# Adding up a modulation product's partial sums: one-column matmuls per piece instead of one gathered sum and a transpose

## The chip, the cores and the metric

The kernel runs on one core of a Trainium2 chip. Its time is the device time of one execution in microseconds (us). The median of three runs of the kernel before is 3281.81 us (3280.72 to 3283.34). The core has a matrix engine (TensorE, PE in the profile; its weight loads are shown apart as PEld), VectorE (DVE), ScalarE (ACT), GpSimd (POOL) and SyncE (SP), which issues the weight transfers. All data is fp32.

## The reference, cut to what matters

The program is two transformer blocks. The second has two layers, each steered by a modulation vector, a product of two small vectors with a large matrix:

```python
c_sil = jax.nn.silu(c)            # (1, 1024)
cc_sil = jax.nn.silu(c_ctx)       # (1024,)
for layer in range(2):
    sh1, sc1, g1, sh2, sc2, g2 = split(c_sil @ mod_w[layer] + mod_b[layer], 6)
    csh1, csc1, cg1, csh2, csc2, cg2 = split(cc_sil @ mod_w[layer] + mod_b[layer], 6)
```

`mod_w[layer]` is 1024 x 6144. The modulation depends on no activation, so it can be computed beside other work.

## The kernel before, in words

Most of the time goes to matrix products written by one function, `linear` (from L1187). It takes a list of groups. A group is up to 512 output features of one product; the weights come in tiles of 512 rows by 512 columns through a ring of four slots. Four PSUM banks hold a group, and groups alternate between the banks 0 to 3 and 4 to 7. TensorE goes through the groups in order; VectorE or ScalarE moves a finished group out ("evacuates" it); TensorE starts group g only when group g - 2 has been emptied. Each call of `linear` is a block: the next one starts when all engines have left it.

The modulation is a side job of three such calls, done by `SideProduct`. The name stage is used here for them:

- Stage 1, in the first block: the gate and up projections of its feed-forward layer (15 groups), beside 8 pieces of layer 0's modulation. A piece is 512 of the 6144 columns.
- Stage 2, right behind it: the down projection (2 groups), beside the other 4 pieces of layer 0.
- Stage 3, in the second block: the gate and up projections of layer 0's feed-forward (15 groups, 512 tokens instead of 256), beside all 12 pieces of layer 1.

For each piece, GpSimd loads the weights, and VectorE (`sum_rows`, L211) multiplies eight weight tiles of 128 x 512 by a scalar of each partition and adds them up, once for each of the two vectors: 16 instructions, which leave two tiles of 128 x 512 in which only the sum over the 128 partitions is missing. VectorE does the pieces between the evacuations; a table `sums` says ahead of which group's evacuation.

The missing sum is TensorE's. Before, near the end of the last group of a stage, `add_rows` (L228) takes each of the 2n tiles as the streamed operand (512 columns) against a 128 x 32 stationary operand that has ones in one column, so that every sum lands in a row of its own of one bank; four such matmuls go to four different sets of 32 columns of the array. `move_rows` (L240) copies the bank to SBUF on VectorE, `turn_rows` (L244) transposes it in four pieces, and `finish` (L252) adds the bias in n instructions and writes the modulation. `add_rows` first waits until the group before the last is emptied, since it writes to one of its banks.

An fp32 matmul is shown in the trace as two records, each with its weight load; a transpose is shown as one.

The order of the work around the change is the order in which the code is written: TensorE's stream in `linear` (L1241 to 1302), VectorE's stream (L1311 to 1329).

Of the kernel before, what the change touches and what calls it, by code (L numbers as in the profile page):

```python
# [21 lines left out]
ALU = mybir.AluOpType  # L22
# [3 lines left out]
P = 128  # L26
# [3 lines left out]
DT = D // P  # L30
# [19 lines left out]
GROUP = 512  # L50
# [125 lines left out]
class SideProduct:  # L176


    HALF = DT // 2
    ROWS = 32  # L180

    def __init__(self, pr, layer, first, n):
        self.pr, self.first, self.n, self.layer = pr, first, n, layer
        self.w = pr.ins["mod_w_2"][layer]
        self.tiles = pr.arena.take("mod_tiles", 2, self.HALF, GROUP)
        self.sums = pr.arena.take("mod_sums", n, 2, GROUP)
        self.picks = pr.arena.take("mod_picks", 2 * self.ROWS)
        self.rows = pr.arena.take("mod_rows", GROUP)
        self.full = [pr.counted(f"mod_tile{i}_full") for i in range(2)]
        self.step = pr.counted("mod_sum_step")  # L190
        self.picked, self.added = pr.counted("mod_picks_set"), pr.counted("mod_rows_added")
        self.moved, self.turned = pr.counted("mod_rows_moved"), pr.counted("mod_rows_turned")
        self.bank = None

    def load(self, pool):
        for i in range(2 * self.n):
# [5 lines left out]
            pool.dma_start(self.tiles[:, i % 2], src).then_inc(self.full[i % 2].sem, 16)  # L202

    def set_picks(self, dve):

        nc, one = self.pr.nc, self.ROWS - 1
        nc.vector.memset(self.picks, 0.0).then_inc(self.picked.sem, 1)
        dve.wait_ge(self.picked.sem, self.picked.at(1))
        nc.vector.memset(self.picks[:, one:one + 1], 1.0).then_inc(self.picked.sem, 1)

# [17 lines left out]

    def add_rows(self, pe, bank):

        nc, one, n = self.pr.nc, self.ROWS - 1, 2 * self.n
        pe.wait_ge(self.picked.sem, self.picked.at(2))
        pe.wait_ge(self.step.sem, self.step.at(DT * self.n))
        for i in range(n):
            g, m = i % 4, i // 4
            last = nc.tensor.matmul(bank[g * self.ROWS:(g + 1) * self.ROWS, :], self.picks[:, one - m:one - m + self.ROWS],
                                    self.sums[:, i // 2, i % 2], start=m == 0, stop=m == n // 4 - 1)
        last.then_inc(self.added.sem, 1)

    def move_rows(self, dve, bank):  # L240
        dve.wait_ge(self.added.sem, self.added.at(1))
        self.pr.nc.vector.tensor_copy(self.rows, bank).then_inc(self.moved.sem, 1)

    def turn_rows(self, pe, bank):  # L244
        nc = self.pr.nc
        pe.wait_ge(self.moved.sem, self.moved.at(1))
        for j in range(4):
            last = nc.tensor.transpose(bank[:, j * P:(j + 1) * P], self.rows[:, j * P:(j + 1) * P], self.pr.tab("ident"))
        last.then_inc(self.turned.sem, 1)

    def finish(self, dve, bank):

        nc, pr, half = self.pr.nc, self.pr, self.n // 2
        dve.wait_ge(self.turned.sem, self.turned.at(1))
        mod = pr.mod[self.layer][:, 4 * self.first:4 * (self.first + self.n), :].rearrange("p (m e j) c -> p e m j c", e=2, j=4)
        bias = pr.cols(f"mod_b{self.layer}", 4 * self.n, 4 * self.first).rearrange("p (m e j) -> p e m j", e=2, j=4)
        src = bank.rearrange("p (j e c m) -> p e m j c", j=4, e=2, c=2)
        for e in range(2):
            for m in range(half):
                nc.vector.tensor_tensor(mod[:, e, m], src[:, e, m], bias[:, e, m].unsqueeze(2).to_broadcast([P, 4, 2]), ALU.add)  # L260

    def close(self):
        for f in self.full:
            f.advance(16 * self.n)
        self.step.advance(DT * self.n)
        self.picked.advance(2)
        for q in (self.added, self.moved, self.turned):
            q.advance(1)
        self.pr.arena.free("mod_tiles", "mod_sums", "mod_picks", "mod_rows")

# [842 lines left out]
class Program:  # L1113
# [73 lines left out]
    def linear(self, groups, loads=(), side=None, skip=0, tail=None):  # L1187
# [7 lines left out]
        nc = self.nc  # L1195
# [4 lines left out]
        start, ends, t = [], [], first  # L1200
        for g in groups:
            n = -(-g["rows"] // (TILE_K * P))
# [11 lines left out]
        sums = [[] for _ in groups]  # L1214
        for s in range(side.n if side else 0):
            sums[skip + s * (len(groups) - skip - 2 * full) // side.n].append(s)

        def banks(gi):
            return self.bank[4 * (gi % 2):4 * (gi % 2) + 4]
# [13 lines left out]
        def wait_emptied(eng, gi):  # L1233
            for name in groups[gi]["evac"]:
                eng.wait_ge(evs[name].sem, evs[name].at(emptied(gi, name)))
# [8 lines left out]
        with nc.Block() as block:  # L1244
# [5 lines left out]
            def _(pe):  # L1250
                for gi, g in enumerate(groups):
# [4 lines left out]
                    if gi >= 1:  # L1256
                        for norm in groups[gi - 1].get("beside", ()):
                            norm.taken(pe)
                    total = g["rows"] // P
                    passes = g.get("passes", (None,))  # L1260
                    for n_pass, tok in enumerate(passes):
                        k0 = 0
                        for i in range(start[gi], ends[gi]):
# [27 lines left out]
                            for norm in beside:  # L1291
                                if n_pass == 0 and norm.place == i - start[gi]:
                                    if gi:
                                        wait_emptied(pe, gi - 1)
                                    norm.add_up(pe, banks(gi + 1)[norm.bank])
                            if side and gi == len(groups) - 1 and i == ends[gi] - 2:
                                wait_emptied(pe, gi - 1)
                                side.add_rows(pe, banks(gi + 1)[0])
                if side:
                    side.turn_rows(pe, banks(len(groups))[1])  # L1300
                if tail:
# [8 lines left out]
            def _(dve):  # L1310
                if side:  # L1311
                    side.set_picks(dve)
                for gi, g in enumerate(groups):
                    for norm in g.get("beside", ()):
                        norm.root_and_scale(dve, banks(gi + 1)[norm.bank])
                    for s in sums[gi]:
                        side.sum_rows(dve, s)
                    if side and gi == len(groups) - 1:
                        side.move_rows(dve, banks(gi + 1)[0])
                    if "vector" in g["evac"]:  # L1320
# [5 lines left out]
                if side:  # L1326
                    side.finish(dve, banks(len(groups))[1])
                if tail:
# [397 lines left out]
    def opening(self, specs, memT):  # L1726
# [33 lines left out]
        vin, vin_odd, win, bin_ = (self.counted(n) for n in ("vectors_landed", "odd_vectors_landed", "mem_ctx_landed", "buckets_landed"))  # L1760
        raw, rawm, normed, vturned = (self.counted(n) for n in ("rows_turned", "turned_moved", "x_normed", "vectors_turned"))
        gturned, gmoved, made, linem = (self.counted(n) for n in ("gain_turned", "gain_moved", "lines_made", "lines_moved"))
# [606 lines left out]
    def experts(self, gate_column, final_gain):  # L2369
# [24 lines left out]
        logits, st, ed = self.counted("logits_ready"), self.counted("route_step"), self.counted("route_exp")  # L2394
        placed, rows, rowsm = self.counted("places_summed"), self.counted("rows_turned"), self.counted("turned_moved")
        gready, gturned, gmoved = self.counted("gated_ready"), self.counted("gated_turned"), self.counted("gated_moved")
# [419 lines left out]
```

## Time and profile before

| | |
|---|---|
| median of three runs | 3281.81 us |
| time of the profiled execution | 3281.81 us |
| its span | 3280.0 us |
| TensorE busy | 3072.0 us (94% of the span) |
| VectorE busy | 970.2 us (30%) |
| ScalarE busy | 468.7 us (14%) |
| GpSimd busy | 175.9 us (5%) |
| granted TensorE clock, mean | 0.969 of full |
| moved by the DMA engines | 560.53 MB, mean 171 GB/s |

The granted clock of TensorE has two levels, 1.0 (2.4 GHz) and 0.5 (1.2 GHz); a value between them is a stretch with both in it. The ends of TensorE's records are modelled: where they follow without a gap, the distance of their starts tells more than the duration of one. Stage 1 ends at 487.5 us of the span, stage 2 at 567.8 us, stage 3 at 1390.3 us.

### The profile page before, as it was taken

The numbers are of one execution on the slowest core, as the hardware profiler recorded it, in microseconds if no ns is written. First come the engines' busy times: TensorE is split into PE (matmuls) and PEld (weight loads), VectorE is DVE, ScalarE is ACT, GpSimd is POOL, SyncE is SP. The second block draws the span as 40 slices with busy tenths as digits, with TensorE's granted clock in tenths as the row PEclk, the third lists the DMA queues.
The fourth block names the chain that finished last, engine by engine and source line by source line (L and its number), as shares of the span: only waits on it lengthen the run. The fifth ranks groups of instructions, "written<-read, shape, count | busy, mean of one in ns | idle before, by whom it ended". The sixth has DMA issues, their size and how long they took to land. (4 is left out here: it accounts for less than half of the span.)

```text
span 3280.0 us, 36625 instructions
## 1 busy us (share of the span) xinstructions
PE 3072.0 (94%) x15125; PEld 1778.6 (54%) x15125; DVE 970.2 (30%) x1946; ACT 468.7 (14%) x993; POOL 175.9 (5%) x210
## 2 busy tenths in 40 slices
PE   8999989798898999999897886999999999999998
PEld 6578868344685644443454774444444444444444
DVE  2422775366643365300374432000000000000001
ACT  1301000231421100000233122000000010100000
POOL 0000000000340000000002410000000000000000
PEclk9999999899998999999998997999999999999999
DMA  7243766112101255321222004988888988898885
GB/s 234 88 142 129 262 208 223 64 56 84 23 3 52 90 206 175 120 71 58 94 77 54 3 1 179 299 274 295 270 296 270 298 271 296 269 300 267 277 292 168
DMA packets 291964, 560.53 MB, mean 171 GB/s; under 512 B 28240, under 2 KB 40908, under 8 KB 291834
## 3 DMA queue, kind: packets, MB, share of 16 engines
q1 hardware_dynamic: 270755, 497.71, 46.4%
q0 software_dynamic: 13856, 53.11, 4.5%
q10 hardware_dynamic: 7223, 7.85, 0.8%
q8 instruction: 97, 1.59, 0.2%
q14 instruction: 33, 0.27, 0.0%
HBM read 557.42 MB, written 1.23 MB: 170 GB/s over the span
## 5 line engine op out<-in xcount | busy, mean ns | idle before, releaser
L1276 PE MATMUL bank<-normed,weight_ring 128*128 128x256 f32 (+2 forms) x2528 | 666.5, 425 | 11.3 <-PEq L2162 7.9
L1276 PEld LDWEIGHTS bank<-normed,weight_ring 128*128 128x128 f32 x2528 | 455.5, 191 | 218.8 <-issue 179.9
L2625 PE MATMUL bank<-weight_ring,work 128*128 128x512 f32 x1024 | 449.4, 593 | 10.1 <-ACT work L2658 10.1
L2625 PE MATMUL bank<-work 128*128 128x512 f32 x768 | 337.5, 592 | 0.0
L2625 PEld LDWEIGHTS bank<-weight_ring,work 128*128 128x128 f32 x1024 | 192.0, 190 | 241.1 <-issue 241.1
L677 PE MATMUL bank<-normed,weight_ring 128*128 128x512 f32 (+1 forms) x704 | 281.7, 561 | 24.7 <-PEq L1374 24.7
L1276 PE MATMUL bank<-work,weight_ring 128*128 128x256 f32 (+2 forms) x928 | 282.1, 462 | 4.3 <-PEq L1244 4.3
L2679 DVE TENSOR_TENSOR work<-bank,work 128x512 f32<-128x512 f32 x56 | 38.8, 692 | 789.1 <-PE bank L2625 789.1
L226 DVE SCALAR_TENSOR_TENSOR work<-work,small 128x512 f32<-128x512 f32 x336 | 237.7, 749 | 29.1 <-DMA work<-in_mod_w 22.7
L2625 PEld LDWEIGHTS bank<-work 128*128 128x128 f32 x768 | 144.7, 190 | 176.0 <-issue 176.0
L1276 PEld LDWEIGHTS bank<-work,weight_ring 128*128 128x128 f32 x928 | 174.8, 191 | 107.8 <-issue 94.2
L677 PEld LDWEIGHTS bank<-normed,weight_ring 128*128 128x128 f32 x704 | 135.6, 194 | 169.7 <-issue 165.4
L2636 PE MATMUL bank<-weight_ring,work 128*128 128x512 f32 x512 | 223.7, 592 | 0.0
L2636 PE MATMUL bank<-work 128*128 128x512 f32 x384 | 167.4, 592 | 0.0
L2636 PEld LDWEIGHTS bank<-weight_ring,work 128*128 128x128 f32 x512 | 96.0, 190 | 114.8 <-issue 114.8
L2684 DVE TENSOR_TENSOR work<-bank,work 128x512 f32<-128x512 f32 x32 | 20.6, 686 | 402.6 <-PE bank L2643 402.6
L2636 PEld LDWEIGHTS bank<-work 128*128 128x128 f32 x384 | 73.0, 190 | 91.8 <-issue 91.8
L2662 ACT ACTIVATE work<-bank 128x512 f32<-128x512 f32 x56 | 33.4, 597 | 404.0 <-PE bank L2625 404.0
L2654 ACT ACTIVATE work<-bank 128x512 f32<-128x512 f32 x56 | 33.4, 597 | 348.1 <-PE bank L2605 348.1
L202 POOL DMA_DIRECT2D work<-in_mod_w x48 | 36.9, 769 | 831.2 <-DVE work L226 499.3
L1943 DVE SCALAR_TENSOR_TENSOR residual<-bank,small,residual 128x256 f32<-128x256 f32 (+1 forms) x44 | 16.9, 452 | 213.3 <-PE bank L1276 213.3
L401 PE MATMUL bank<-work 64*64 64x64 f32 x1280 | 53.0, 222 | 18.6 <-DVE work L454 8.2
(346 smaller groups left out, 2500.2 us busy)
## 6 DMA issues: line engine op xcount, KB each, us to landing
weight_ring<-in_moe_w_gate SPq DMA_DIRECT2D x64, 1024.0 KB, 5.1
weight_ring<-in_moe_w_up SPq DMA_DIRECT2D x64, 1024.0 KB, 5.1
weight_ring<-in_moe_w_down SPq DMA_DIRECT2D x64, 1024.0 KB, 5.0
work<-in_mod_w POOLq DMA_DIRECT2D x48, 1024.0 KB, 6.2
work<-in_moe_w_gate SPq DMA_DIRECT2D x48, 1024.0 KB, 5.1
work<-in_moe_w_up SPq DMA_DIRECT2D x48, 1024.0 KB, 5.1
work<-in_moe_w_down SPq DMA_DIRECT2D x48, 1024.0 KB, 5.0
weight_ring<-in_w_in SPq DMA_DIRECT2D x36, 1024.0 KB, 6.0
```

Of the source, the lines that this page charges most:

```text
L202: pool.dma_start(self.tiles[:, i % 2], src).then_inc(self.full[i % 2].sem, 16)
L226: last = nc.vector.scalar_tensor_tensor(acc, w, scale, acc, ALU.mult, ALU.add)
L401: last = nc.tensor.matmul(B[d][rows[h], hd * CHUNK:(hd + 1) * CHUNK], N[rows[h], lv % 2, 4 * d + hd], XT[rows[h], d, 1, hd], start=True, s ...
L677: last = self.nc.tensor.matmul(self.bank(t)[:, 0:a.shape[-1]], tile[:, j * P:(j + 1) * P], a, start=k == 0, stop=k == DT - 1)
L1276: last = nc.tensor.matmul(banks(gi)[j][:, to], w[:, k, j * P:(j + 1) * P], a, start=k0 + k == 0, stop=k0 + k == total - 1)
L1943: last = self.nc.vector.scalar_tensor_tensor(self.xT[:, t, tok], src, column(t), self.xT[:, t, tok], ALU.mult, ALU.add)
L2625: last = nc.tensor.matmul(self.bank[b], xg[:, kk], w[:, k], start=kk == 0, stop=kk == DT - 1)
L2636: last = nc.tensor.matmul(self.bank[2 + b], hid[:, kk], w[:, k], start=kk == 0, stop=kk == n_down * TILE_K - 1)
L2654: nc.scalar.activation(hid[:, 4 * q:4 * q + 4].rearrange("p k s -> p (k s)"), self.bank[4 + q % 2], ACT.Copy).then_inc(moved.sem, 1)
L2662: nc.scalar.activation(hk[:, q % 2], self.bank[2 * (q % 2)], ACT.Silu).then_inc(silu.sem, 1)
L2679: nc.vector.tensor_tensor(hk[:, q % 2], self.bank[2 * (q % 2) + 1], hk[:, q % 2], ALU.mult).then_inc(mult.sem, 1)
L2684: last = nc.vector.tensor_tensor(a, self.bank[4 + i], a, ALU.add)
```

## The change

The missing sum is made in another form. A new method `columns` takes each 128 x 128 quarter of a tile as the stationary operand and streams one column of ones: the result is a column of 128 numbers, already spread over the partitions as the modulation wants it. There are 8 such matmuls for a piece (4 quarters, 2 vectors), each a product of its own. They are put into TensorE's stream piece by piece: two groups behind the group beside which VectorE made the sums, into a free corner (columns 256 and on) of that group's banks in stages 1 and 2; in stage 3, whose groups fill the banks, all wait for the last two groups, which use only two of their four banks. What is left over is done after the last group, behind the emptying of the last two. The copy, the four transposes and the matrix of ones are gone. `finish` adds the bias by one instruction for each column pair, 4n of them instead of n.

```diff
-    def add_rows(self, pe, bank):
...
-        for i in range(n):
-            g, m = i % 4, i // 4
-            last = nc.tensor.matmul(bank[g * self.ROWS:(g + 1) * self.ROWS, :], self.picks[:, one - m:one - m + self.ROWS],
-                                    self.sums[:, i // 2, i % 2], start=m == 0, stop=m == n // 4 - 1)
-        last.then_inc(self.added.sem, 1)
...
-            last = nc.tensor.transpose(bank[:, j * P:(j + 1) * P], self.rows[:, j * P:(j + 1) * P], self.pr.tab("ident"))
...
-                nc.vector.tensor_tensor(mod[:, e, m], src[:, e, m], bias[:, e, m].unsqueeze(2).to_broadcast([P, 4, 2]), ALU.add)
+    def place(self, s, j):
+
+        at = 256 + 2 * (4 * s + j)
+        return self.pr.bank[self.banks[s][j % len(self.banks[s])]][:, at:at + 2]
...
+    def columns(self, pe, s, banks):
         nc = self.pr.nc
+        self.banks[s] = banks
+        pe.wait_ge(self.step.sem, self.step.at(DT * (s + 1)))
         for j in range(4):
+            for c in range(2):
+                last = nc.tensor.matmul(self.place(s, j)[:, c:c + 1], self.sums[:, s, c, j * P:(j + 1) * P],
+                                        self.pr.tab("ones")[:, 0:1], start=True, stop=True)
+        last.then_inc(self.products.sem, 1)
+
+    def finish(self, dve):
+        nc, pr = self.pr.nc, self.pr
+        dve.wait_ge(self.products.sem, self.products.at(self.n))
+        for s in range(self.n):
+            for j in range(4):
+                tile = 4 * (self.first + s) + j
+                nc.vector.tensor_scalar(pr.mod[self.layer][:, tile, :], self.place(s, j), pr.col(f"mod_b{self.layer}", tile), None, ALU.add)
...
+        columns = [[] for _ in range(len(groups) + 2)]
+        for gi in range(len(groups)):
+            for i, s in enumerate(sums[gi]):
+                columns[max(gi + 2, len(groups) - 2 + (s >= side.n // 2)) if full else gi + 2].append(s)
...
+                    for s in columns[gi]:
+                        side.columns(pe, s, [4 * (gi % 2) + j for j in range(2 if full else 0, 4)])
...
-                            if side and gi == len(groups) - 1 and i == ends[gi] - 2:
-                                wait_emptied(pe, gi - 1)
-                                side.add_rows(pe, banks(gi + 1)[0])
                 if side:
-                    side.turn_rows(pe, banks(len(groups))[1])
+                    for gi in range(max(0, len(groups) - 2), len(groups)):
+                        if columns[gi + 2]:
+                            wait_emptied(pe, gi)
+                        for s in columns[gi + 2]:
+                            side.columns(pe, s, [4 * (gi % 2) + j for j in range(4)])
```

TensorE's instructions in stages 1 and 2 before (L1276 are the projections, L236 `add_rows`, L248 `turn_rows`; the first L1244 ends stage 1):

```order
L1276 MATMUL bank<-normed,weight_ring 128x256 x312
L236 MATMUL bank<-work 32x512 x16
L1276 MATMUL bank<-normed,weight_ring 128x256 x8
L248 MATMUL bank<-tables,work 128x128 x4
L1244 UNCONDITIONAL_BRANCH
L1249 UNCONDITIONAL_BRANCH
L1276 MATMUL bank<-work,weight_ring 128x256 x168
L236 MATMUL bank<-work 32x512 x8
L1276 MATMUL bank<-work,weight_ring 128x256 x8
L248 MATMUL bank<-tables,work 128x128 x4
```

And the end of the same two stages after the change (L1262 are the projections, L231 `columns`):

```order
L1262 MATMUL bank<-normed,weight_ring 128x256 x32
L231 MATMUL bank<-tables,work 128x1 x8
L1262 MATMUL bank<-normed,weight_ring 128x256 x16
L231 MATMUL bank<-tables,work 128x1 x8
L1262 MATMUL bank<-normed,weight_ring 128x256 x16
L231 MATMUL bank<-tables,work 128x1 x8
L1228 UNCONDITIONAL_BRANCH
L1233 UNCONDITIONAL_BRANCH
L1262 MATMUL bank<-work,weight_ring 128x256 x176
L231 MATMUL bank<-tables,work 128x1 x32
```

In stage 1 seven pieces now stand between groups and the eighth behind the last group; in stage 2 all four pieces stand behind the last group.

TensorE in stage 3, before:

```order
L1276 MATMUL bank<-normed,weight_ring 128x512 x312
L236 MATMUL bank<-work 32x512 x24
L1276 MATMUL bank<-normed,weight_ring 128x512 x8
L248 MATMUL bank<-tables,work 128x128 x4
L1244 UNCONDITIONAL_BRANCH
```

and after:

```order
L1262 MATMUL bank<-normed,weight_ring 128x512 x288
L231 MATMUL bank<-tables,work 128x1 x48
L1262 MATMUL bank<-normed,weight_ring 128x512 x16
L231 MATMUL bank<-tables,work 128x1 x48
L1262 MATMUL bank<-normed,weight_ring 128x512 x16
L1228 UNCONDITIONAL_BRANCH
```

The 24 wide matmuls and 4 transposes have become two runs of 48 one-column matmuls, one ahead of each of the last two groups.

VectorE at the end of stage 3, before (L2351 empties the up projection, L242 is `move_rows`, L260 `finish`):

```order
L2351 TENSOR_TENSOR work<-bank,work 128x512 x4
L242 COPY work<-bank 128x512
L2351 TENSOR_TENSOR work<-bank,work 128x512 x2
L260 TENSOR_TENSOR small<-bank,work 128x8 x12
L1244 UNCONDITIONAL_BRANCH
```

and after (L241 is the new `finish`):

```order
L2334 TENSOR_TENSOR work<-bank,work 128x512 x6
L241 TENSOR_SCALAR small<-bank,work 128x2 x48
L1228 UNCONDITIONAL_BRANCH
```

The copy is gone from between the evacuations, and 48 small instructions stand behind the last one where there were 12.

## Rows read from the trace of the kernel before

**Rows 1.** The page's part 1: engine, busy us (share of the span), instructions.

```profile
PE 3072.0 (94%) x15125; PEld 1778.6 (54%) x15125; DVE 970.2 (30%) x1946; ACT 468.7 (14%) x993; POOL 175.9 (5%) x210
```

**Rows 2.** Groups by line: names, shapes, count | busy us, mean ns | idle before, releaser.

```profile
L236 PE MATMUL bank<-work 128*32 128x512 f32 x96 | 13.7, 722 | 9.4 <-DVE work L2028 9.4
...
L260 DVE TENSOR_TENSOR small<-bank,work 128x8 f32<-128x8 f32 x24 | 2.0, 156 | 0.0
```

**Rows 3.** Timeline, end of stage 1: start us, us, engine, line, names, count, idle before.

```profile
324.84 140.76 PE L1276 MATMUL bank<-normed,weight_ring 128*128 128x128 f32 x677
...
458.09 1.41 DVE L2047 TENSOR_TENSOR work<-bank,work 128x256 f32<-128x256 f32 x4
...
473.21 1.78 DVE L2028 SCALAR_TENSOR_TENSOR work<-bank,work 128x255 f32<-128x255 f32 x4
...
475.04 6.40 PE L236 MATMUL bank<-work 128*32 128x512 f32 x32 [9.44 <-DVE work L2028]
...
485.13 0.91 ACT L2040 ACTIVATE work<-work 128x256 f32<-128x256 f32 x2 [28.15 <-PE bank L1276]
...
486.81 0.67 DVE L260 TENSOR_TENSOR small<-bank,work 128x8 f32<-128x8 f32 x8
...
487.78 4.55 PE L1276 MATMUL bank<-work,weight_ring 128*128 128x256 f32 x20 [2.25 <-PEq L1244]
```

**Rows 4.** Timeline, end of stage 2, TensorE, VectorE and ScalarE.

```profile
560.47 1.92 PE L236 MATMUL bank<-work 128*32 128x512 f32 x16
...
566.08 1.42 DVE L1939 TENSOR_TENSOR residual<-bank,residual 128x256 f32<-128x256 f32 x4 [2.93 <-PE bank L1276]
567.42 0.38 DVE L260 TENSOR_TENSOR small<-bank,work 128x8 f32<-128x8 f32 x4
...
568.07 0.72 ACT L1380 ACTIVATE work<-residual 128x256 f32<-128x256 f32 x2 [82.04 <-PEq L1244]
```

**Rows 5.** Timeline, end of stage 3, TensorE and VectorE.

```profile
1375.69 5.36 PE L236 MATMUL bank<-work 128*32 128x512 f32 x48
...
1388.15 1.29 DVE L2351 TENSOR_TENSOR work<-bank,work 128x512 f32<-128x512 f32 x2 [6.34 <-PE bank L1276]
1389.36 0.96 DVE L260 TENSOR_TENSOR small<-bank,work 128x8 f32<-128x8 f32 x12
...
1390.62 9.66 PE L1276 MATMUL bank<-work,weight_ring 128*128 128x512 f32 x18 [2.07 <-PEq L1244]
```

**Rows 6.** Timeline, router's logits in the second block; gains after a norm on VectorE.

```profile
1976.01 6.97 PE L2403 MATMUL bank<-work,normed 128*128 128x8 f32 x32 [10.15 <-PEq L1717]
...
1982.84 3.44 PE L2407 MATMUL bank<-tables,normed 128*128 128x128 f32 x16
...
580.83 2.17 DVE L2080 TENSOR_SCALAR small<-small,work 128x2 f32<-128x2 f32 x16 [0.32 <-PEq L1374]
```

**Rows 7.** Groups by line on TensorE, two forms with few columns.

```profile
L409 PE MATMUL bank<-work 64*64 64x64 f32 x1280 | 53.1, 224 | 0.0
...
L1276 PE MATMUL bank<-normed,weight_ring 128*128 128x128 f32 x352 | 41.3, 275 | 0.0
```

**Rows 8.** Windows: length, busy PE PEld DVE ACT POOL, granted clock, DMA share, GB/s.

```profile
466.00:470.00 4.00, 0.00 (x0) 0.00 (x0) 3.31 (x5) 0.00 (x0) 0.00 (x0) 1.00 1.02 375
470.00:474.00 4.00, 0.00 (x0) 0.00 (x0) 3.93 (x8) 0.00 (x0) 0.00 (x0) 0.55 0.32 122
...
478.00:482.00 4.00, 4.00 (x23) 1.17 (x16) 0.48 (x1) 0.00 (x0) 0.00 (x0) 0.67 0.00 0
...
1392.00:1395.00 3.00, 3.00 (x5) 1.30 (x4) 0.00 (x0) 0.00 (x0) 0.00 (x0) 0.50 0.19 72
1395.00:1399.00 4.00, 4.00 (x10) 1.73 (x9) 0.00 (x0) 0.00 (x0) 0.00 (x0) 0.95 0.00 0
...
1978.00:1982.00 4.00, 4.00 (x21) 4.00 (x20) 0.00 (x0) 0.00 (x0) 0.00 (x0) 0.50 0.00 0
1982.00:1986.00 4.00, 4.00 (x20) 4.00 (x21) 1.23 (x12) 0.00 (x0) 0.00 (x0) 0.51 0.00 0
```

More of the change, by code:

```diff
@@ L179 @@
     HALF = DT // 2
-    ROWS = 32
     def __init__(self, pr, layer, first, n):
@@ L186, in __init__ @@
         self.sums = pr.arena.take("mod_sums", n, 2, GROUP)
-        self.picks = pr.arena.take("mod_picks", 2 * self.ROWS)
-        self.rows = pr.arena.take("mod_rows", GROUP)
         self.full = [pr.counted(f"mod_tile{i}_full") for i in range(2)]
         self.step = pr.counted("mod_sum_step")
-        self.picked, self.added = pr.counted("mod_picks_set"), pr.counted("mod_rows_added")
-        self.moved, self.turned = pr.counted("mod_rows_moved"), pr.counted("mod_rows_turned")
-        self.bank = None
+        self.products = pr.counted("mod_columns_made")
+        self.banks = {}
     def load(self, pool):
@@ L202, in load @@
             pool.dma_start(self.tiles[:, i % 2], src).then_inc(self.full[i % 2].sem, 16)
[L204 to L209, printed above, removed]
     def sum_rows(self, dve, s):
@@ L227, in sum_rows @@
                 last.then_inc(self.step.sem, 1)
-    def add_rows(self, pe, bank):
-        nc, one, n = self.pr.nc, self.ROWS - 1, 2 * self.n
-        pe.wait_ge(self.picked.sem, self.picked.at(2))
-        pe.wait_ge(self.step.sem, self.step.at(DT * self.n))
-        for i in range(n):
-            g, m = i % 4, i // 4
-            last = nc.tensor.matmul(bank[g * self.ROWS:(g + 1) * self.ROWS, :], self.picks[:, one - m:one - m + self.ROWS],
-                                    self.sums[:, i // 2, i % 2], start=m == 0, stop=m == n // 4 - 1)
-        last.then_inc(self.added.sem, 1)
@@ L240, in move_rows @@
[L240 to L244, printed above, removed]
+    def place(self, s, j):
+        at = 256 + 2 * (4 * s + j)
+        return self.pr.bank[self.banks[s][j % len(self.banks[s])]][:, at:at + 2]
+    def columns(self, pe, s, banks):
         nc = self.pr.nc
-        pe.wait_ge(self.moved.sem, self.moved.at(1))
+        self.banks[s] = banks
+        pe.wait_ge(self.step.sem, self.step.at(DT * (s + 1)))
@@ L247, in turn_rows @@
         for j in range(4):
-            last = nc.tensor.transpose(bank[:, j * P:(j + 1) * P], self.rows[:, j * P:(j + 1) * P], self.pr.tab("ident"))
[L249 to L259, printed above, removed]
-                nc.vector.tensor_tensor(mod[:, e, m], src[:, e, m], bias[:, e, m].unsqueeze(2).to_broadcast([P, 4, 2]), ALU.add)
+            for c in range(2):
+                last = nc.tensor.matmul(self.place(s, j)[:, c:c + 1], self.sums[:, s, c, j * P:(j + 1) * P],
+                                        self.pr.tab("ones")[:, 0:1], start=True, stop=True)
@@ L265, in close @@
         self.step.advance(DT * self.n)
[L266 to L269, printed above, removed]
+        self.products.advance(self.n)
+        self.pr.arena.free("mod_tiles", "mod_sums")
 def in_step(solve, scan=None):
@@ L1310, in _ @@
             def _(dve):
-                if side:
-                    side.set_picks(dve)
                 for gi, g in enumerate(groups):
@@ L1317, in _ @@
                         side.sum_rows(dve, s)
-                    if side and gi == len(groups) - 1:
-                        side.move_rows(dve, banks(gi + 1)[0])
                     if "vector" in g["evac"]:
@@ L1326, in _ @@
                 if side:
-                    side.finish(dve, banks(len(groups))[1])
+                    side.finish(dve)
                 if tail:
@@ L1760, in opening @@
         vin, vin_odd, win, bin_ = (self.counted(n) for n in ("vectors_landed", "odd_vectors_landed", "mem_ctx_landed", "buckets_landed"))
-        raw, rawm, normed, vturned = (self.counted(n) for n in ("rows_turned", "turned_moved", "x_normed", "vectors_turned"))
+        raw, rawm, normed, vturned = (self.counted(n) for n in ("x_turned", "x_turned_moved", "x_normed", "vectors_turned"))
         gturned, gmoved, made, linem = (self.counted(n) for n in ("gain_turned", "gain_moved", "lines_made", "lines_moved"))
@@ L2394, in experts @@
         logits, st, ed = self.counted("logits_ready"), self.counted("route_step"), self.counted("route_exp")
-        placed, rows, rowsm = self.counted("places_summed"), self.counted("rows_turned"), self.counted("turned_moved")
+        placed, rows, rowsm = self.counted("places_summed"), self.counted("h_turned"), self.counted("h_rows_ready")
         gready, gturned, gmoved = self.counted("gated_ready"), self.counted("gated_turned"), self.counted("gated_moved")
```

## The prediction, made before the changed kernel ran

> **What bounds the kernel now.** I read the page's part 1 first: TensorE is busy 94% of the span [rows 1], so what its stream gains or loses is time, except where it stands still anyway. The groups by line gave the price of the old way: 96 records of `add_rows` in 13.7 us, 24 small additions, and 9.4 us in which TensorE stood still ahead of `add_rows` [rows 2]. The timelines of the three stage ends show where that lies.
>
> At the end of stage 1 TensorE has run without a gap from 324.84 to 465.60 us and then waits 9.44 us, until VectorE, which is late with its sums, has emptied group 13 at 474.99; the 32 records of `add_rows` then run at half clock for 6.4 us, and after the rest of the last group the bias is added and the next stage starts at 487.78 [rows 3]. VectorE was late for group 12 too: it came to it at 458.09 [rows 3]. In stages 2 and 3 nobody waits for `add_rows`: it costs its own length, 1.9 and 5.4 us [rows 4, 5]. At every stage end the additions of `finish` stand on the path: the next block's first work starts 0.2 to 0.3 us behind them [rows 3 to 5].
>
> **The price of one new record.** The change issues 192 one-column matmuls (64, 32 and 96 in the three stages), 384 records. The nearest row is the router's product, 128 x 128 stationary and 8 columns streamed: 32 records in 6.97 us, 0.218 us each, at granted clock 0.50 [rows 6, 8]. At full clock the nearest is the same stationary size with 128 columns: 352 records in 41.3 us, 0.117 each [rows 7]. Half of 0.218 is 0.109, just below it, as it should be if a record with few columns costs its weight load and this goes with the clock. I take 0.109 us at full clock and 0.218 at half. Bounds: 0.218 at either clock above (if the 0.218 had nothing to do with the clock); below, 0.0415, the 64 x 64 form, 1280 records in 53.1 us [rows 7], or less.
>
> On this the Trainium skill speaks against me. Its page "TensorE: Matmul & The Clock Gate", section "Back-to-back issue gap", lists about 60 cycles, some 25 ns, as the distance of lone matmuls with 1 to 64 columns, and says of streams with weight loads that both operations set the pace. By the 25 ns alone the 384 records would be 9.6 us instead of 41.9 us, and the change would about break even; no run here shows one column, but the eight-column row, 0.218 us at half clock, sides with the second half of that section.
>
> **The price of the clock.** TensorE falls to 0.5 after standing still: it stopped at 465.60 and the windows give full clock to 470 and 0.55 over 470 to 474, so it fell at 470.4, 4.8 us later [rows 3, 8]. It came back at 480.6 (0.67 over 478 to 482), 5.6 us after the wide matmuls of 475.04 began. Does a stream of one-column matmuls count as work? In the router's product TensorE's records fill 1978 to 1982 entirely and the clock is 0.50; the whole 6.97 us did not raise it, and 3.44 us of transposes behind them go on at 0.51 [rows 6, 8]. So I take it that it counts as standing still: 4.8 us into such a run the clock halves, and afterwards wide matmuls run at half clock for some 4.8 us (in the block behind stage 3 they start at 1390.62, and 0.95 over 1395 to 1399 puts the rise at 1395.4 [rows 5, 8]), which loses 2.4 us. The page named above, Part 1, says that the clock follows how busy TensorE has been lately; read as busy time, that would keep the clock up. That reading is the rival "clock stays".
>
> **VectorE's additions.** L260 costs 0.08 us each (0.96 for 12) [rows 5]. The new form takes its bias as a pointer scalar, one per partition; the same form with two columns is L2080, 16 in 2.17 us, 0.135 each [rows 6]. So `finish` costs 4.3, 2.2 and 6.5 us where it cost 0.67, 0.38 and 0.96 [rows 3 to 5]. At 0.08, the low bound, it would be 5.3 us less in all.
>
> **Stage 1.** The wait and `add_rows` go; what is late next is TensorE itself with VectorE close behind. Of group 14's 32 records (0.215 each) half ran before the wait, so without inserts TensorE would end at 465.60 + 3.44 = 469.0. Seven pieces ahead of it, 16 records or 1.74 us each, make it 481.2. VectorE: group 12 ends on TensorE at 455.3 + 5 x 1.74 = 464.0, ScalarE's activations take 1.8, the up evacuation 1.4, piece 7's sums 11.1 and group 13's evacuation 2.7: 481.0. The two meet, the wait is gone. Piece 7 ends at 483.0, the last evacuation beside it, `finish` at 487.3: before it was 487.5. Gain 0, by my rounding. The 9.4 us saved as a wait are paid as 12 us of inserts. A 1.74 us insert should leave the clock up. The two memsets saved at each stage's start lie beside TensorE's start: nothing.
>
> **Stage 2.** `add_rows` removed: -1.85. Before, from the last projection to the next block: evacuation, 4 additions, 0.27 to ScalarE's start, 2.2 us in all [rows 4]. Now the evacuation hides behind two pieces' columns, and 64 records stand there: 7.0 us at full clock. With the clock falling after 4.8 us (44 records), 20 are left at 0.218: 9.2. Then 0.1, 2.2 for `finish`, 0.27: 11.8. Difference 11.8 - 2.2 - 1.85 = +7.8, and some 0.7 for the norm behind it, whose matmuls start colder: +8.5. With the clock up: +5.6.
>
> **Stage 3.** TensorE is the bound throughout; VectorE waited there. `add_rows` removed: -5.4. Two runs of 96 records: 10.5 us each at full clock. Falling after 4.8 us: 44 records, then 52 x 0.218 = 11.3, 16.1 in all, and 2.4 for the half clock in the group behind: 18.5, twice 37.0. `finish` +5.5. TensorE then stands still some 8 us instead of 2.07 ahead of the down projection. Its first microseconds were at half clock before too, 1392 to 1395 [rows 8], 1.5 us lost; now 2.4: +0.8 rounded. Sum -5.4 + 37.0 + 5.5 + 0.8 = +37.9; with the clock up -5.4 + 21.0 + 5.5 + 0.8 = +21.9.
>
> **The sum.** 0 + 8.5 + 37.9 = +46.4. The profiled execution took 3281.81 us, which is also the median of the runs, 1.81 above its span: 3328.2, say 3328. The weight transfers, the loads of modulation weights and ScalarE's stream keep their order and have slack.
>
> **Rivals.**
> - Clock stays at full in the runs of one-column matmuls: 0 + 5.6 + 21.9 = +27.5, 3309. For it: TensorE counts as busy in them without a gap. Against it: the router's stretch [rows 6, 8].
> - A record costs 0.218 us at any clock. Stage 3: 192 x 0.218 = 41.9, -5.4, +6.3: +42.8. Stage 2: 14.0 + 2.6 - 2.2 - 1.85: +12.5. Stage 1: inserts of 3.5 us; TensorE ends with piece 7 at 496.3, `finish` at 500.6: +13. In all +68, 3350. Against it: the 0.117 row [rows 7]. Small falls of the clock at stage 1's inserts would go the same way, a few us.
> - Not slower: the next weight load hides behind the record before, so that a one-column record costs a quarter of 0.107, 0.027 us, as the `add_rows` records do, which went four abreast (48 in 5.36 us, each 0.427 long at this rate) [rows 5], and small additions cost 0.08. Then stage 1 keeps the gain from its lost wait (-7.7: VectorE bounds it, group 13 emptied at about 475), stage 2 is 0.0, stage 3 -5.4 + 5.2 + 3.0 + 0.4 = +3.2: -4.5, 3277. It decides below some 0.042 us a record, since about 300 records lie on the path. Against it: 128 x 128 loads of the same array columns can't go abreast as 32-column ones do, and 0.117 and 0.218.
>
> **How the numbers follow.** Forecast (clock falls) 0.58, clock stays 0.28, dear records 0.09, cheap records 0.05. About 0.2% (6.6 us) is what a measurement of this kernel can tell from no change. All cases but the last are slower; the last is split: faster 0.03, same 0.02, slower 0.95. The range goes from 3303 (clock stays, `finish` at 0.08) to 3345; above it lies most of the dear case, below it the cheap one.
>
> **What would show it.** Right: new matmul records 0.109 us apart for about 4.8 us of each run in stage 3, then 0.218, clock 0.50 in windows with TensorE fully busy; the run of 96 about 16 us; no wait of TensorE ahead of group 14's second half; stage 1 as long as before; `finish` at 0.135 us each; VectorE the last at each stage end. Wrong: a clock of 1.0 through the runs, records under 0.1 or near 0.2 at full clock, or falls of the clock in stage 1.

## The result and the profile after

The changed kernel takes 3333.88 us (median of four runs, 3332.98 to 3334.88) against 3281.26 us for the kernel before (four runs, 3278.77 to 3283.34): a ratio of 1.016, 95% interval 1.0145 to 1.0174. It is 52.6 us slower; 46.4 had been forecast. Its profiled execution has a span of 3332.6 us, 52.6 more than before.

The page's part 1, the first line of engines (busy us, share of the span, instructions), which answers to [rows 1]:

```profile
PE 3122.0 (94%) x15401; PEld 1836.2 (55%) x15401; DVE 977.3 (29%) x2009; ACT 468.7 (14%) x993; POOL 175.7 (5%) x210
```

TensorE is busy 50.0 us longer at an unchanged share of 94%: in the net the loss is work in its stream, though one wait went (9.44 us ahead of `add_rows`) and others grew (at the stage ends).

The groups by line for the two new kinds of instruction, `columns` on TensorE and the new `finish` on VectorE (count | busy us, mean ns | idle before, releaser), which answer to [rows 2]:

```profile
L231 PE MATMUL bank<-tables,work 128*128 128x1 f32 x384 | 59.5, 290 | 0.0
...
L241 DVE TENSOR_SCALAR small<-bank,work 128x2 f32<-128x2 f32 x96 | 12.4, 207 | 7.0 <-PE bank L231 7.0
```

384 records take 59.5 us where 96 took 13.7. VectorE's additions take 12.4 us where they took 2.0, and 7.0 us of idle time now stand ahead of them: VectorE waits for TensorE's columns.

The end of stage 1, timeline of TensorE and then VectorE (start us, us, engine, line, names, count, idle before), answering to [rows 3]:

```profile
320.15 1.95 PE L1038 MATMUL bank<-work,tables 128*128 128x128 f32 x16
...
474.60 1.84 PE L231 MATMUL bank<-tables,work 128*128 128x1 f32 x16
...
483.30 1.84 PE L231 MATMUL bank<-tables,work 128*128 128x1 f32 x16
489.64 5.89 PE L1262 MATMUL bank<-work,weight_ring 128*128 128x256 f32 x13 [4.50 <-PEq L1228]
...
484.51 0.76 DVE L2030 TENSOR_TENSOR work<-bank,work 128x256 f32<-128x256 f32 x2 [1.56 <-ACT work L2023]
485.18 4.15 DVE L241 TENSOR_SCALAR small<-bank,work 128x2 f32<-128x2 f32 x32
```

The 9.44 us wait is gone, and the last columns begin right behind the last group. TensorE then stands still for 4.50 us, until the 32 additions (4.15 us) are done.

To compare stage 1 alone a common point ahead of it is needed, since the profiled executions differ by 1.9 us before its start, where the programs do the same. The same product of the norm in the kernel before, in TensorE's timeline:

```profile
318.25 1.95 PE L1059 MATMUL bank<-work,tables 128*128 128x128 f32 x16
```

From there to the first matmul of the next stage it is 169.53 us before (318.25 to 487.78 [rows 3]) and 169.49 us after (320.15 to 489.64). The forecast for stage 1 was 0.

The end of stage 2 (TensorE, VectorE, ScalarE), answering to [rows 4]:

```profile
568.67 8.62 PE L231 MATMUL bank<-tables,work 128*128 128x1 f32 x64
...
568.87 1.41 DVE L1922 TENSOR_TENSOR residual<-bank,residual 128x256 f32<-128x256 f32 x4 [12.01 <-PE bank L1262]
577.33 2.12 DVE L241 TENSOR_SCALAR small<-bank,work 128x2 f32<-128x2 f32 x16 [7.04 <-PE bank L231]
...
579.73 0.72 ACT L1363 ACTIVATE work<-residual 128x256 f32<-128x256 f32 x2 [95.32 <-PEq L1228]
```

The 64 records stand alone for 8.6 us, the evacuation of 568.87 is hidden beside them, and `finish` starts only at 577.33.

The end of stage 3 (TensorE, then VectorE), answering to [rows 5]:

```profile
1366.80 18.00 PE L231 MATMUL bank<-tables,work 128*128 128x1 f32 x96
1384.66 16.62 PE L1262 MATMUL bank<-normed,weight_ring 128*128 128x512 f32 x32
1401.12 18.18 PE L231 MATMUL bank<-tables,work 128*128 128x1 f32 x96
1419.15 16.44 PE L1262 MATMUL bank<-normed,weight_ring 128*128 128x512 f32 x32
1443.32 6.86 PE L1262 MATMUL bank<-work,weight_ring 128*128 128x512 f32 x10 [7.73 <-PEq L1228]
...
1435.63 1.29 DVE L2334 TENSOR_TENSOR work<-bank,work 128x512 f32<-128x512 f32 x2 [66.15 <-PE bank L1262]
1436.84 6.18 DVE L241 TENSOR_SCALAR small<-bank,work 128x2 f32<-128x2 f32 x48
```

Two runs of 96 records of 17.9 and 18.0 us (starts 1366.80 to 1384.66 and 1401.12 to 1419.15); the wide groups behind them take some 16.5 us each instead of 13.7; the 48 additions take 6.18 us, and TensorE stands still 7.73 us.

Windows of the same trace, answering to [rows 8] (length, busy time of PE, PEld, DVE, ACT, POOL, granted clock, DMA share, GB/s):

```profile
366.00:486.00 120.00, 119.14 (x615) 106.50 (x613) 99.08 (x179) 7.73 (x18) 8.98 (x12) 1.00 0.72 244
...
1366.00:1370.00 4.00, 4.00 (x31) 3.52 (x29) 2.48 (x4) 0.00 (x0) 0.00 (x0) 0.94 0.42 130
1370.00:1384.00 14.00, 14.00 (x67) 14.00 (x67) 0.00 (x0) 0.00 (x0) 0.00 (x0) 0.50 0.01 1
1384.00:1388.00 4.00, 4.00 (x8) 2.15 (x9) 0.00 (x0) 0.00 (x0) 0.00 (x0) 0.50 0.00 0
...
1400.00:1404.00 4.00, 4.00 (x28) 3.28 (x28) 0.00 (x0) 1.09 (x2) 0.00 (x0) 0.95 0.30 92
1404.00:1419.00 15.00, 15.00 (x72) 15.00 (x72) 0.00 (x0) 0.00 (x0) 0.00 (x0) 0.50 0.12 46
...
488.00:494.00 6.00, 4.36 (x10) 3.53 (x11) 1.33 (x11) 0.00 (x0) 1.49 (x2) 0.57 0.38 126
```

From 1370 to 1384 TensorE's records fill the window (14.00 of 14.00 us) and the granted clock is 0.50, in the middle of a stage that ran at 1.00 before. The 0.94 over 1366 to 1370 puts the fall at 1369.5, 2.7 us into the run; the 0.95 over 1400 to 1404 puts the second at 1403.6, 2.5 us into it. The seven inserts of stage 1, 1.70 us each, lie in 366 to 486, where the clock stays at 1.00.

The starts of the same instructions in the two traces give an account by stage (after minus before, us):

| stretch | difference | forecast |
|---|---|---|
| ahead of stage 1 (same program) | +1.9 | |
| stage 1 | 0.0 | 0 |
| stage 2 | +9.8 | +7.8 |
| norm and what stands ahead of stage 3 | +0.1 | +0.7 |
| stage 3 up to the down projection's first matmul | +40.9 | +37.1 |
| down projection (colder start) | +0.6 | +0.8 |
| the rest | -0.7 | |
| sum | +52.6 | +46.4 |

The stages themselves come to +51.4. The 1.9 us ahead of them do not belong to the change: over the nine traces of this case the product of the norm that starts at 318.25 and 320.15 here starts between 317.76 and 320.15, and at 318.02 and 320.03 in two kernels that do the same as the kernel before up to there. From the down projection's first matmul to the end it takes 1887.3 to 1889.4 us in the nine, 1889.4 before and 1889.3 after.

### The profile page after: what moved, and what is told of

Read it like the earlier page. It is cut to its first block and busy times, and to the rows that moved or that the text cites. A ratio compares the mean times of both kernels' runs of the same rounds, so it can differ in the third digit from the quotient of the medians.

```text
span 3332.6 us, 37240 instructions
## 1 busy us (share of the span) xinstructions
PE 3122.0 (94%) x15401; PEld 1836.2 (55%) x15401; DVE 977.3 (29%) x2009; ACT 468.7 (14%) x993; POOL 175.7 (5%) x210
## 5 line engine op out<-in xcount | busy, mean ns | idle before, releaser
L1262 PE MATMUL bank<-normed,weight_ring 128*128 128x256 f32 (+2 forms) x2528 | 674.7, 428 | 13.0 <-PEq L2145 7.9
L1262 PEld LDWEIGHTS bank<-normed,weight_ring 128*128 128x128 f32 x2528 | 458.0, 192 | 221.3 <-issue 182.4
L1262 PE MATMUL bank<-work,weight_ring 128*128 128x256 f32 (+2 forms) x928 | 285.5, 467 | 12.2 <-PEq L1228 12.2
L1262 PEld LDWEIGHTS bank<-work,weight_ring 128*128 128x128 f32 x928 | 177.3, 193 | 116.5 <-issue 102.0
```

Source lines behind the costliest of these rows:

```text
L1262: last = nc.tensor.matmul(banks(gi)[j][:, to], w[:, k, j * P:(j + 1) * P], a, start=k0 + k == 0, stop=k0 + k == total - 1)
```

## The experiments

The theory: the loss is the number of new records, made dearer by the half clock into which a run of one-column matmuls falls, plus VectorE's additions on the path at the stage ends. Rivals: the records are dear for another reason, and the additions are hidden. All experiments start from the changed kernel but the last two, which start from the kernel before. Differences from the changed kernel are taken between medians; the kernel before, measured with each set, moved by at most 1.7 us between them.

**Stream 128 columns of ones instead of one.** The weight loads, their number and their places stay.

```diff
+WIDE = 128
...
+    def wide(self, s, j, c):
+        at = 256 + 2 * (4 * s + j) + c
+        return self.pr.bank[self.banks[s][j % len(self.banks[s])]][:, at:at + WIDE]
...
-                last = nc.tensor.matmul(self.place(s, j)[:, c:c + 1], self.sums[:, s, c, j * P:(j + 1) * P],
-                                        self.pr.tab("ones")[:, 0:1], start=True, stop=True)
+                last = nc.tensor.matmul(self.wide(s, j, c), self.sums[:, s, c, j * P:(j + 1) * P],
+                                        self.pr.tab("ones")[:, 0:WIDE], start=True, stop=True)
```

> The changed kernel with one size changed: each of the 192 new matmuls streams 128 columns of ones instead of one (128 equal columns; the later matmuls overwrite all but the first). Theory 'the clock': a one-column record costs its weight load and halves the clock after a few microseconds because the array does almost nothing; with 128 columns the record costs the same 0.107 us at full clock, the clock stays at 1.0, each run of 96 records takes 10.3 us instead of 18.0 and the groups behind run at full speed again (-2.7 and -2.3): 3334 - 15 - 5 - 2 (stage 2) = 3312. Rival 'loads set the clock, not what is streamed': clock falls as before, 3334. Rival 'load and stream add up': a record becomes 0.16 to 0.21 us at full clock, 3325 to 3345.

Measured: 3309.28 us (3308.47 to 3313.26, four runs), ratio to the kernel before 1.0085, interval 1.0068 to 1.0102. That is 24.6 us faster than the changed kernel, for 128 times the columns. Timeline of TensorE in stage 3, and windows:

```profile
1362.27 10.88 PE L236 MATMUL bank<-tables,work 128*128 128x128 f32 x96
1372.99 13.90 PE L1267 MATMUL bank<-normed,weight_ring 128*128 128x512 f32 x32
1386.72 10.88 PE L236 MATMUL bank<-tables,work 128*128 128x128 f32 x96
...
1362.00:1373.00 11.00, 11.00 (x99) 10.76 (x98) 2.48 (x4) 0.00 (x0) 0.00 (x0) 1.00 0.18 49
```

A run of 96 records takes 10.7 us (1362.27 to 1372.99), 0.112 each, the granted clock is 1.00 in it, and the group behind takes 13.7 us again (1372.99 to 1386.72). Both rivals fall: with the same loads the clock stays up, so it does not go by the loads, and load and stream do not add up.

**The same one-column matmuls in other places.** In stage 3, three ahead of each of the 32 wide matmuls of the last two groups; `columns_one_by_one` is `columns` as a generator, which issues one matmul at each call.

```diff
-                    for s in columns[gi]:
-                        side.columns(pe, s, [4 * (gi % 2) + j for j in range(2 if full else 0, 4)])
+                    small = iter(())
+                    if full and columns[gi]:
+                        small = side.columns_one_by_one(pe, columns[gi], [4 * (gi % 2) + j for j in range(2, 4)])
...
+                                        for _ in range(3):
+                                            next(small, None)
                                         last = nc.tensor.matmul(banks(gi)[j][:, to], w[:, k, j * P:(j + 1) * P], a,
```

> The changed kernel with stage 3's 96 one-column matmuls spread, three ahead of each of the 32 wide matmuls of the last two groups, instead of two runs of 48. Same instructions, other places. Theory 'the clock': it stays at 1.0 since wide matmuls fill more than half of the time; gain 15.3 us in the records and 5 us in the wide ones, 3313. Rival 'records dear for another reason': the same 18 us per 96 records wherever they stand, 3334.

Measured: 3312.87 us (3310.88 to 3316.36, four runs), ratio 1.0095, interval 1.0078 to 1.0112: 21.0 us faster than the changed kernel with not one instruction fewer. Timeline of TensorE, and windows:

```profile
1365.24 0.72 PE L242 MATMUL bank<-tables,work 128*128 128x1 f32 x6
1365.82 1.10 PE L1280 MATMUL bank<-normed,weight_ring 128*128 128x512 f32 x2
1366.77 0.72 PE L242 MATMUL bank<-tables,work 128*128 128x1 f32 x6
...
1365.00:1389.00 24.00, 24.00 (x128) 16.59 (x127) 2.48 (x4) 0.00 (x0) 0.00 (x0) 1.00 0.21 66
1389.00:1414.00 25.00, 25.00 (x130) 16.83 (x129) 0.00 (x0) 1.09 (x2) 0.00 (x0) 1.00 0.27 85
```

From one set of three to the next it is 1.53 us, in which the two records of the wide matmul take some 0.86 by the rate of [rows 5] (32 in 13.7 us); the six one-column records share the other 0.67, 0.11 each. The clock is 1.00 throughout. So a one-column record costs 0.11 us at full clock, as forecast, and its doubling in the changed kernel is a matter of what stands beside it. How much must stand beside it was not tried.

**The old way in stage 3 alone.**

```diff
-                self.linear(groups, side=SideProduct(self, 1, 0, 12), skip=5)
+                self.linear(groups, side=RowSide(self, 1, 0, 12), skip=5)
```

`RowSide` is the class of the kernel before, with its calls in `linear` put back beside the new ones.

> The changed kernel with the old way of adding the rows in stage 3 alone (gathered sum, copy, transposes, 12 additions); stages 1 and 2 as changed. If the stages add up as the two traces' clock-face differences say (stage 1 0.0, stage 2 +9.8, stage 3 with what follows +41), it is 3281 + 10 = 3291. If stage 1 hides a gain or a loss that another stage gave back, it lies more than 4 us off that.

Measured: 3292.43 us (3291.62 to 3294.54, seven runs), ratio 1.0032, interval 1.0021 to 1.0044. Stages 1 and 2, which this run leaves as in the changed kernel, cost about 10 us together, as the account by stage said, so stage 3 is the other 41. TensorE's timeline at the end of stage 3:

```profile
1386.48 5.36 PE L312 MATMUL bank<-work 128*32 128x512 f32 x48
...
1401.40 49.14 PE L1360 MATMUL bank<-work,weight_ring 128*128 128x512 f32 x110 [2.06 <-PEq L1326]
```

The 5.36 us of [rows 5] are back, and TensorE stands still 2.06 us instead of 7.73.

**One addition for a piece.**

```diff
-        return self.pr.bank[self.banks[s][j % len(self.banks[s])]][:, at:at + 2]
+        return self.pr.bank[self.banks[s][-1]][:, at:at + 2]
...
-                nc.vector.tensor_scalar(pr.mod[self.layer][:, tile, :], self.place(s, j), pr.col(f"mod_b{self.layer}", tile), None, ALU.add)
+            src = pr.bank[self.banks[s][-1]][:, at:at + 8].rearrange("p (j c) -> p j c", c=2)
+            bias = pr.cols(f"mod_b{self.layer}", 4, tile).unsqueeze(2).to_broadcast([P, 4, 2])
+            nc.vector.tensor_tensor(pr.mod[self.layer][:, tile:tile + 4, :], src, bias, ALU.add)
```

> The changed kernel, but all four column pairs of a piece lie side by side in one bank, and the bias is added by one instruction for a piece (24 in all instead of 96). Theory: the additions stand on the path at each stage end at 0.13 us each and now cost 0.08 for a quarter of them: 12.4 us become 2.0, and the idle time of TensorE behind stage 1 becomes too short for the clock to fall (2.3 us): 3334 - 10.4 - 2.3 = 3321. Rival: the additions lie beside something else of the same length at the stage ends, 3330 or more.

Measured: 3320.99 us (3319.16 to 3322.22, four runs), ratio 1.0119, interval 1.0102 to 1.0136: 12.9 us faster than the changed kernel. The first matmuls behind stage 1, the end of stage 2, the additions of stage 3 and the first matmuls behind it, and the window behind stage 1:

```profile
484.97 15.35 PE L1263 MATMUL bank<-work,weight_ring 128*128 128x256 f32 x70 [1.01 <-PEq L1229]
...
561.01 9.31 PE L231 MATMUL bank<-tables,work 128*128 128x1 f32 x64
571.49 6.30 PE L1380 MATMUL bank<-work,tables 128*128 128x256 f32 x16 [1.17 <-ACT work L1364]
...
1428.64 0.95 DVE L242 TENSOR_TENSOR small<-bank,work 128x8 f32<-128x8 f32 x12
...
1429.90 20.41 PE L1263 MATMUL bank<-work,weight_ring 128*128 128x512 f32 x47 [2.50 <-PEq L1229]
...
488.00:494.00 6.00, 6.00 (x30) 5.28 (x29) 3.03 (x6) 0.00 (x0) 0.00 (x0) 1.00 0.92 335
```

At the three stage ends TensorE stands still 1.01, 1.17 and 2.50 us where it stood 4.50, 2.90 and 7.73. The clock stays at 1.00 over 488 to 494, where the changed kernel had 0.57: the idle time made by 32 small additions also put the start of stage 2 at half clock. From stage 2's first matmul to its columns it is 76.04 us (484.97 to 561.01) where the changed kernel took 79.03 (489.64 to 568.67), 3.0 us less. The additions are on the path, at 0.08 us each in this form (0.95 for 12). The edit also gathers a piece's columns in one bank. In stage 3 that changed nothing on TensorE: the two runs of 96 records take 18.1 and 18.3 us.

**Both edits together**, 128 columns and one addition for a piece.

> The changed kernel with both edits, 128 columns of ones and one addition for a piece. What is left then is the bare number of records at full clock. If the two gains are independent (24.6 and 12.9 us measured) this is 3334 - 37.5 = 3296, still some 14 us above the kernel before: 192 records of 0.112 in stage 3 (21.4) less 5.4, and some 3 us in stage 2, less what stage 1 gains from its lost wait. If one of the two had given back what the other took, it is above 3302.

Measured: 3295.74 us (3292.40 to 3296.94, four runs), ratio 1.0043, interval 1.0028 to 1.0058. The gains add up: 38.1 us together, 24.6 and 12.9 alone. TensorE in stage 3:

```profile
1356.27 10.88 PE L236 MATMUL bank<-tables,work 128*128 128x128 f32 x96
1366.99 13.90 PE L1268 MATMUL bank<-normed,weight_ring 128*128 128x512 f32 x32
...
1407.84 12.69 PE L1268 MATMUL bank<-work,weight_ring 128*128 128x512 f32 x29 [2.51 <-PEq L1234]
```

What is left against the kernel before, 14.8 us (3280.94 in this set), is mostly the number of new records at full clock: 192 at 0.112 are 21.4 us in stage 3, where `add_rows` needs 5.36. It is a net figure. By the traces stage 3 with what stands ahead of it takes 16.4 us more than before and stage 2 takes 3.8 more, while stage 1 takes 3.4 less and the norm behind stage 2 takes 0.9 less.

**A bank that need not be waited for**, in the kernel before. In the last group of stages 1 and 3 only two of four banks are used; `spare` is true there.

```diff
-                                wait_emptied(pe, gi - 1)
-                                side.add_rows(pe, banks(gi + 1)[0])
+                                if not spare:
+                                    wait_emptied(pe, gi - 1)
+                                side.add_rows(pe, banks(gi)[2] if spare else banks(gi + 1)[0])
```

> The kernel before with one wait less: add_rows writes to bank 2 of the last group (256 features wide, so it uses only banks 0 and 1) and not to a bank of group 13, whose emptying it had to wait for. Theory 'late sums': the 9.4 us that TensorE waits at the end of stage 1 are mostly VectorE's sums of the last piece, which end 2.7 us before group 13 is emptied: gain 2.7 us, 3280. Rival 'the bank': the wait is the bank's, and 9 us go: 3273.

Measured: 3277.91 us (3273.62 to 3279.98, eleven runs), ratio 0.9992, interval 0.9983 to 1.0001. By time alone this is not clear of no change. The trace settles the question; VectorE's last sums and TensorE's `add_rows`:

```profile
466.03 5.76 DVE L226 SCALAR_TENSOR_TENSOR work<-work,small 128x512 f32<-128x512 f32 x8 [1.55 <-DMA work<-in_mod_w]
...
471.94 6.04 PE L236 MATMUL bank<-work 128*32 128x512 f32 x32 [6.56 <-DVE work L226]
```

The sums end at 471.70 (the evacuation behind them starts there) and `add_rows` starts at 471.94. TensorE still stands idle for 6.56 us, now named as waiting for L226, the sums. Stage 1 takes 166.29 us instead of 169.53. So the bank accounted for some 2.9 us of the 9.44, and the late sums for the rest. Not all of that is VectorE's own work: it waited 1.55 us for the last modulation weights [1.55 <-DMA], and 1.78 us at the same place in the kernel before.

**The sums a group earlier as well.**

```diff
-            sums[skip + s * (len(groups) - skip - 2 * full) // side.n].append(s)
+            sums[skip + s * (len(groups) - skip - (2 if full else early)) // side.n].append(s)
...
-        self.linear(groups, side=SideProduct(self, 0, 0, 8), skip=5)
+        self.linear(groups, side=SideProduct(self, 0, 0, 8), skip=4)
```

> As e5_free_bank, and the eight pieces of stage 1 are summed beside groups 4 to 12 instead of 5 to 13, so that VectorE has all sums before TensorE comes to add_rows. Theory: the 9.4 us wait goes and add_rows runs at full clock (3.4 us instead of 6.4): stage 1 ends 12.4 us earlier, 3270, below both kernels. Rival: VectorE, now fuller at the start of the stage, empties groups late and TensorE waits there instead: 3276 or more.

Measured: 3269.76 us (3267.73 to 3272.20, six runs), ratio 0.9968, interval 0.9956 to 0.9980. It is 11.2 us faster than the kernel before measured with it (3280.94) and 64 us faster than the changed kernel. TensorE at the start and the end of stage 1, then VectorE:

```profile
320.03 1.95 PE L1059 MATMUL bank<-work,tables 128*128 128x128 f32 x16
...
439.81 27.57 PE L1280 MATMUL bank<-normed,weight_ring 128*128 128x256 f32 x127
467.31 3.64 PE L236 MATMUL bank<-work 128*32 128x512 f32 x32
470.88 3.72 PE L1280 MATMUL bank<-normed,weight_ring 128*128 128x256 f32 x16
...
477.29 14.91 PE L1280 MATMUL bank<-work,weight_ring 128*128 128x256 f32 x68 [2.25 <-PEq L1248]
...
450.09 10.18 DVE L226 SCALAR_TENSOR_TENSOR work<-work,small 128x512 f32<-128x512 f32 x14
...
463.97 0.88 DVE L2031 TENSOR_SCALAR work<-bank,work 128x256 f32<-128x256 f32 x2 [2.38 <-PE bank L1280]
```

The last sums end at 460.2, 7 us before TensorE asks for them; TensorE runs from one group into `add_rows` without a gap, the 32 records take 3.6 us instead of 6.40, and stage 1 takes 157.26 us (320.03 to 477.29) instead of 169.53: 12.3 us less. The rival, VectorE emptying groups late, does not show: TensorE has no gap from 320.03 until `turn_rows`.

## Why the prediction was right, and where it was off

The time came out 5.9 us above the forecast and inside the range. The main mechanism is the one that was forecast; one of its terms was mis-sized and one was left out. Point by point:

- **Price of a record.** Forecast 0.109 and 0.218 us. Measured: at half clock 67 records in 14.00 us, 0.21 each; at full clock 0.106 in the inserts of stage 1 (16 in 1.70 us) and some 0.11 in the run with other places. The eight-column row of [rows 6] and its half were the right neighbours; taken by the distance of starts (1976.01 to 1982.84) that row gives 0.213 instead of 0.218. The rival of dear records at any clock is refuted by that same run.
- **The clock falls in a run of one-column matmuls.** Right; two experiments that keep the clock up by different edits are 21.0 and 24.6 us faster. The fall was forecast for runs only, and the 1.70 us inserts did leave the clock at 1.00. The Trainium skill's "TensorE: Matmul & The Clock Gate", Part 1, ties the clock to how busy TensorE has lately been; here busy time of the records was 14.00 of 14.00 us at 0.50, so the trace does not agree with reading that as the busy time of the records, and the measurement decides.
- **How soon it falls.** This term was mis-sized. I took 4.8 us from one fall after an idle time [rows 3, 8] and used it as a constant. In stage 3 it took 2.7 and 2.5 us, in stage 2 some 5.5 (1.00 up to 574, then 0.55 over 574 to 576). It is not a constant of the code either: the same columns of stage 2 ran 4.2, 4.0 and 4.8 us before the fall in the runs with other places, with the old way in stage 3 and with one addition. The two runs in stage 3 took 35.9 us instead of 32.2: +3.7 us, most of what the sum lacks. The groups behind them took 2.7 and 2.5 us more instead of 2.4.
- **Stage 1.** Forecast 0, measured 0.0, by the working given: the inserts are 1.70 us each, TensorE and VectorE meet at the end (VectorE's last sums and evacuation end at 482.9, the last columns start at 483.30), and the removed wait is paid back as inserts. The 1.70 us of an insert and the 4.15 us of additions are close to the 1.74 and 4.3 that were forecast, so the 0 rests on its terms and not on luck alone; that two sums meet within a microsecond is partly luck.
- **Stage 2.** Forecast +7.8, measured +9.8. One step is missing in it: the idle time that the longer `finish` makes behind stage 1. It was counted in stage 1, but not what it does to the clock at the start of stage 2. The stretch from stage 2's first matmul to its last evacuation is 79.23 us against 78.30, which with the removed 1.85 is 2.8 us for the cold start. I had priced that very effect behind stage 3 and left it out here. What stands behind the last evacuation cost 0.7 us less than forecast (the columns 8.7 us instead of 9.2). How the two parts share the loss differs from one execution to the next, their sum does not: stage 2 takes 90.56 us here, and 90.47 and 90.46 in the traces with other places and with the old way in stage 3.
- **`finish`.** Forecast 0.135 us for each addition, measured 0.129 (12.4 us for 96). On the path at all three stage ends, as the one-addition run shows by TensorE's idle times.
- **Norm behind stage 2.** Forecast +0.7, measured between +0.1 and +0.3: it spends most of its time waiting for ScalarE.
- **The rival that would have ended on the other side** needed records of 0.027 us. The cheapest that any run shows, in the inserts of stage 1, come to 0.106.

One part stays open: what sets the moment at which the clock falls in such a run (2.5, 2.7 and 5.5 us in the changed kernel) was not tried. And the prediction gave the loads of modulation weights slack, which the kernel before did not have everywhere: VectorE waited 1.78 us for them at the last piece of stage 1. At the last piece in the changed kernel that wait is not there, so the sum did not suffer.

## What to carry to other kernels

Where few columns are streamed, count what a matmul costs in the operand that is held: making the wide operand stationary saved 511 of 512 streamed columns and still took four times as long (59.5 us of records for 13.7, and still 21.4 for 5.36 in stage 3 with the clock kept up). The loads of `add_rows` in the kernel before and of one insert in the changed kernel, both at full clock, point to why:

```profile
1376.15 0.13 PEld L236 LDWEIGHTS bank<-work 128*32 128x32 f32 x4 [0.30 <-issue]
...
373.88 1.97 PEld L231 LDWEIGHTS bank<-tables,work 128*128 128x128 f32 x16
```

Four loads of 32 columns take 0.13 us, and 16 of 128 columns take 1.97. That the load and not a fixed cost of each instruction sets the 0.11 us is argued from these lines and from the 64 x 64 form of [rows 7] at 0.0415 us a record; no experiment changed the size of the held operand alone.

Keep runs of nearly empty matmuls short, or lay them between full ones; if they must stand together, streaming more columns can be cheaper than streaming one. And when TensorE waits near the end of a stage, look first at which engine is late and whether its work can start earlier: VectorE's sums a group earlier, with a bank that is free, gave 11 us, where the change, which took the waiting instructions away and laid others between the groups, moved stage 1 by nothing.

## What the runs showed of the hardware that was not expected

- With 128 x 128 fp32 weights, a record with 128 streamed columns costs 0.112 us and one with one column 0.106 at full clock: the 127 further columns cost 0.006 us.
- The granted clock fell during one-column runs with TensorE's records back to back, 2.3 to 2.7 us into those of stage 3 and 4.0 to 5.5 us into that of stage 2, in the changed kernel and the runs that keep this code.
- The fall after TensorE stopped behind stage 1 was no steadier: 3.7 us behind its last record in the changed kernel, 4.2 with 128 columns, 1.2 with other places and 0.8 with the old way in stage 3, against 4.8 in the kernel before [rows 3, 8]. In all four of the former the idle time was 4.5 us and stage 2 started at half clock; one of 1.01 us left it at 1.00.
